# Two-layer decoder step on eight cores: memory keys between the loads, the first mixer reordered with the sample's memory attention in slots, and the causal mask as a matmul

### What is the reference?

```
for layer l in (0, 1):
    z = rmsnorm(h, g_mix[l]) @ w_in[l]              # 512 token columns | 512 memory-query columns
    if l == 0:  tok = pool_mix(z_tok)               # trailing means over 2, 4, 8, 16 tokens, minus the
                                                    # token, per group of 128 channels, then w_pool, scale
    if l == 1:  tok = causal attention (8 heads of 64) with a forget bias, over the shared K/V
    qm  = rmsnorm(z_mem per head of 128)
    mo  = softmax(qm @ mem_k[l]^T / sqrt(128)) @ mem_v[l]   # 4 heads, 256 memory rows
    h   = h + concat(tok, mo) @ w_out[l]
    h   = h + swiglu(rmsnorm(h), w_gu[l], w_down[l])        # inner width 2816
    after layer 0: shared K/V and log-forget values are projected from h
```

### Which lines change?

1. **Loads and memory keys.** LOADS begins with the memory, then the sample, then the prompt. After the first three loads PE runs the norm of the memory, then four more loads, and from there each unit of the memory keys is cut in two, memory_project (the 16 matmuls) and memory_keys (the transposes), with four loads (or, for the last, the norm of tile 4) between the halves. The memory's outputs get buffers of their own (mout, in the area of xn), so they no longer pass through stg.
2. **No barrier.** w0in gets an SBUF area that nothing else holds before it, and everything else of the mixer lies behind it. POOL issues w0in right behind w_mkv, w0out when the values of unit (0, 1) are projected, wpl when those of (1, 1) are.
3. **First mixer.** Tile 4: in_proj and pooling, but no memory attention and no out_proj yet. For tiles 0 to 3: in_proj, then the memory attention of the prompt with the pooled mean of group h made by DVE ahead of head h's product (pool_mean), then the four w_pool matmuls (pooled), then the norm of the next tile, then one slot0, then out_proj. After each head of the memory attention all engines run a slot0 too: 5, 5, 5 and 4 slots in the four tiles.
4. **slot0** s holds values and denominators of sequence s-2, the transposes of s, and the scores of s-1. Keys, transposed keys, values and probabilities have two buffers each; DVE makes all copies to mksT0 and takes a reciprocal in place of ACT's ln and exp. POOL issues the values of s and the keys of s+2 in its slot s, two of them between its pooled sums of a tile (ahead of groups 1 and 2), the rest behind them. out_proj of tile 4 comes after the last head of tile 3.
5. **Mask.** On a diagonal block PE adds, after the scores, a matmul of the identity by a 128x128 matrix later_b that is 0 where the key is not later than the query and -1e9 elsewhere, into the same bank; exp then gives 0. POOL's mask is gone, and L860 waits for the exp alone.

The core of the diff:

```diff
-    LOADS = [("x", i, t) for i in range(NT) for t in range(TILES[i][1] // 128)] + [("m", 0), ("m", 1)]
+    LOADS = [("m", 0), ("m", 1), ("x", 4, 0)] + [("x", i, t) for i in range(4) for t in range(4)]
...
+        load(LOADS[0:3])
         w.wait_ge(*T.at("cb", 0))
         norm(("mem",))
+        load(LOADS[3:7])
+        for u in range(4):
+            memory_project(*UNITS[u])
+            if u < 3:
+                load(LOADS[7 + 4 * u:11 + 4 * u])
+            else:
+                norm(("mix", 0, 4))
+            memory_keys(*UNITS[u])
-        fence(e, w, "pe", 0)
...
+        in_proj(0, 4, w0in)
+        norm(("mix", 0, 0))
+        for i in range(4):
+            in_proj(0, i, w0in)
+            if i == 0:
+                pooled(4)
...
+            mem_scores(0, i, 0)
+            mem_prompt(0, i)
+            pooled(i)
+            if i < 3:
+                norm(("mix", 0, i + 1))
+                slot0()
+            else:
...
+                out_proj(0, 4)
                 norm(("ffn", 0, 4))
                 norm(("ffn", 0, 0))
             out_proj(0, i)
...
-                e.matmul(bk[:, nq0:512], lhsT=KTp[kc // 4][hp, c, ...], rhs=qT[hp, c, nq0:512],
-                         start=True, stop=True).then_inc(*B.full(key))
+                diagonal = kc >= 4 * J
+                mm = e.matmul(bk[:, nq0:512], lhsT=KTp[kc // 4][hp, c, ...], rhs=qT[hp, c, nq0:512],
+                              start=True, stop=not diagonal, skip_group_check=True)
+                if diagonal:
+                    w.wait_ge(*T.at("later", 0))
+                    mm = e.matmul(bk[:, nq0:nq0 + 128], lhsT=ident_b, rhs=later_b[:, :], start=False, stop=True, ...)
+                mm.then_inc(*B.full(key))
...
+        def slot0():                                   # POOL
+            s = count["slot0"]
+            count["slot0"] += 1
+            if s < STEPS0:
+                if s >= 2:
+                    w.wait_ge(*B.filled(("mns", s - 2)))
+                load0(mvs0, cmv, "mvs", s)
+            if s + 2 < STEPS0:
+                w.wait_ge(*B.filled(("mt", s)))
+                load0(mks0, cmk, "mks", s + 2)
...
         load_sq("wmkv1", wmkv[1], w_mkv[1])
-        fence(e, w, "pool", 0)
         load_sq("w0in", w0in, w_in[0])
+        w.wait_ge(*B.filled(("mvb", 0, 1)))
         load_sq("w0out", w0out, w_out[0])
+        w.wait_ge(*B.filled(("mvb", 1, 1)))
...
-            mask(*blocks[0])
-            mask(*blocks[1])
             for k in range(len(blocks)):
-                if k + 2 < len(blocks):
-                    mask(*blocks[k + 2])
                 if k % 4 == 3:
                     slot()
```

More of the change, by code:

```diff
@@ L254, in build_program @@
     kb16 = sb("kb16", [128, 512], BF16, a)
-    a = [R0]
-    w0in = sb("w0in", [128, 8, D], BF16, a)
+    mout = {}
+    for l in range(2):
+        a = [place["xn3"] if l == 0 else place["xn1"]]
+        for mc in range(2):
+            for kv in "vk":
+                mout[(kv, l, mc)] = sb("mout%s%d%d" % (kv, l, mc), [128, 512], F32, a)
+    a = [R0 + 16384]
     w0out = sb("w0out", [128, 8, D], BF16, a)
@@ L671, in ffn, with load @@
             hook(NT)
-        w.wait_ge(T.sem("cst"), 16)
-        for ld in LOADS:
-            s = stg_t(("ld", ld))
-            w.wait_ge(*stg_in(("ld", ld)))
-            for half in range(2):
-                key = ("ld", ld, half)
+        def load(lds):
+            for ld in lds:
+                s = stg_t(("ld", ld))
+                w.wait_ge(*stg_in(("ld", ld)))
+                for half in range(2):
+                    key = ("ld", ld, half)
+                    bk = B.take(WIDE, key)
+                    w.wait_ge(*B.empty(key))
+                    for j in range(4):
+                        kk = half * 4 + j
+                        tr = e.transpose(bk[:, j * 128:(j + 1) * 128], s[:, kk * 128:(kk + 1) * 128], ident)
+                    tr.then_inc(*B.full(key))
@@ L719, in pe, with pooled @@
             tr.then_inc(*B.full(key))
-        for i in TILE_ORDER:
+        def pooled(i):
             n = TILES[i][1]
-            norm(("mix", 0, i))
-            in_proj(0, i, w0in)
             w.wait_ge(T.sem("wpl"), 16)
@@ L1073, in act, with projected @@
+        load(LOADS[0:3])
+        norm(("mem",))
+        load(LOADS[3:7])
+        for u in range(4):
+            memory_project(u)
+            if u < 3:
+                load(LOADS[7 + 4 * u:11 + 4 * u])
+            else:
+                norm(("mix", 0, 4))
+            memory_keys(u)
+        def projected(i):
             n = TILES[i][1]
-            norm(("mix", 0, i), B.filled(("op", 0, TILE_ORDER[k - 2], 7)) if k >= 2 else None)
             for c in range(8):
@@ L1093, in act @@
                 e.activation(out=CAT[(0, i)][:, g, 0:n], in_=B.t(key)[:, 0:n], func=AF.Identity, scale=vcol(V_PSC + g)).then_inc(*B.drain(key))
-            if i == 4:
+        projected(4)
+        norm(("mix", 0, 0))
+        for i in range(4):
+            projected(i)
+            if i == 0:
+                pooled(4)
                 for hb in range(2):
@@ L1417, in dve @@
+        e.memset(zes[:, :, :, :], 0.0).then_inc(*T.inc("zes0", 0))
+        load(LOADS[0:3])
+        memory_norm(0)
+        load(LOADS[3:7])
+        for u in range(4):
+            memory_project(u)
+            if u < 3:
+                load(LOADS[7 + 4 * u:11 + 4 * u])
+            memory_keys(u)
+            if u == 3:
+                norm(("mix", 0, 4))
+        w.wait_ge(*B.filled(("mvb", 1, 1)))
         e.memset(zte[:, :, :], 0.0).then_inc(*T.inc("zte0", 0))
-        e.memset(zes[:, :, :, :], 0.0).then_inc(*T.inc("zes0", 0))
@@ new lines, in dve @@
+        projected(4)
+        for g in range(4):
+            pool_mean(4, g)
+        for g in range(4):
+            e.tensor_copy(out=zst[:, g, :].rearrange("p (b j) -> p b j", b=BPC), in_=zes[:, g, :, 9:24]).then_inc(*T.inc("zst", g))
+        norm(("mix", 0, 0))
+        for i in range(4):
+            projected(i)
+            mem_prompt(0, i)
+            if i == 3:
+                w.wait_ge(*B.filled(("zs", 1)))
+                e.tensor_copy(out=zst[:, :, 0:15], in_=zte[:, :, 513:528]).then_inc(*T.inc("tail", 3))
+            else:
+                w.wait_ge(*T.at("y", (i, 3)))
+                e.tensor_copy(out=zte[:, :, 0:16], in_=zte[:, :, 512:528]).then_inc(*T.inc("tail", i))
+            if i < 3:
+                norm(("mix", 0, i + 1))
+                slot0()
+            else:
+                out_proj(0, 4)
```

527 lines of the change are left out of this document (264 added, 263 removed).

### What does the profiler show before the change?

The page is one execution under the profiler, slowest core; times in us unless marked ns, Lnnn a source line. Parts: engine busy times, 40 slices in busy tenths (PEclk is TensorE's granted clock), DMA queues, the critical chain, the costliest instruction groups (busy, mean ns, idle before and its releaser), DMA issues.

```text
span 2671.5 us, 43446 instructions; the slowest of 8 cores (2648.4 to 2671.5 us)
## 1 busy us (share of the span) xinstructions
PE 2149.8 (80%) x15144; PEld 1122.7 (42%) x15144; DVE 980.5 (37%) x1945; ACT 763.6 (29%) x1567; POOL 457.2 (17%) x582
## 2 busy tenths in 40 slices
PE   4433666699999998666676787898799899999998
PEld 3122222244444443333334354455355544444445
DVE  1311333354324445444433323223322344433445
ACT  1212433340111011322234343444454441111012
POOL 0012000200000001121224252344244200000000
PEclk9655778799999999666675857656755799999999
DMA  8166000232133105354465364466666342123103
GB/s 216 56 104 87 1 0 1 32 55 37 21 48 48 25 1 89 59 92 90 90 112 81 57 90 72 67 95 97 85 101 97 57 64 32 23 41 48 24 1 135
DMA packets 130346, 168.90 MB, mean 63 GB/s; under 512 B 12140, under 2 KB 73708, under 8 KB 130139
## 3 DMA queue, kind: packets, MB, share of 16 engines
q0 software_dynamic: 115328, 134.39, 35.0%
q1 hardware_dynamic: 14811, 31.74, 3.3%
HBM read 278.90 MB, written 20.51 MB: 112 GB/s over the span
## 4 chain that ended last, share of the span: by engine, by line
PE 66%; issue 10%; ACT 9%; DVE 7%; DMA 5%; POOL 2%; ACTq 0%; DVEq 0%; SPq 0%; POOLq 0%; another core or an unknown queue 0%
PE bank L652 24%; PE bank L668 12%; PE bank L631 4%; PE bank L443 4%; PE bank L778 4%; PE bank L840 3%; PE bank L584 3%; PE bank L860 3%; DMA mks<-cmk 2%; DMA stg<-xp 2%; PE bank L421 2%; ACT PT L1188 2%; PE bank L552 2%; ACT rstd L930 1%; ACT xn L941 1%
## 5 line engine op out<-in xcount | busy, mean ns | idle before, releaser
L652 PE MATMUL bank<-xn,wgu 128*128 128x512 bf16 (+1 forms) x3520 | 654.1, 348 | 2.7 <-DVE xn L1229 2.5
L652 PEld LDWEIGHTS bank<-xn,wgu 128*128 128x128 bf16 x3520 | 316.4, 98 | 337.2 <-issue 6.6
L1282 DVE TENSOR_TENSOR hT<-bank,hT 128x512 f32<-128x512 f32 (+1 forms) x560 | 327.5, 607 | 118.4 <-PE bank L631 60.1
L1039 ACT ACTIVATE sg<-bank 128x512 f32<-128x512 f32 (+1 forms) x220 | 117.0, 533 | 800.5 <-PE bank L652 797.4
L668 PE MATMUL bank<-aT,wdn 128*128 128x512 bf16 (+1 forms) x1760 | 329.4, 348 | 1.2 <-DVE hT L1282 0.8
L1371 DVE TENSOR_TENSOR aT<-bank,sg 128x512 bf16<-128x512 f32 (+1 forms) x220 | 134.0, 611 | 483.9 <-PE bank L652 482.7
L668 PEld LDWEIGHTS bank<-aT,wdn 128*128 128x128 bf16 x1760 | 157.4, 98 | 169.6 <-issue 6.9
L1698 POOL DMA_INDIRECT Vr<-cv,idx x128 | 123.0, 961 | 491.5 <-PE bank L555 238.8
L1188 ACT ACTIVATE PT<-bank,biasJ 128x512 bf16<-128x512 f32 (+1 forms) x320 | 186.8, 617 | 61.2 <-PE bank L840 29.2
L1313 DVE COPY KTg<-bank 128x1024 bf16<-128x1024 bf16 x144 | 99.1, 688 | 264.1 <-PE bank L584 259.4
L840 PE MATMUL bank<-qT,KTp 64*128 64x512 bf16 (+1 forms) x320 | 171.5, 541 | 0.1
(11 more groups left out here) (235 smaller groups left out, 2219.6 us busy)
## 6 DMA issues: line engine op xcount, KB each, us to landing
wgu<-w_gu POOLq DMA_DIRECT2D x44, 512.0 KB, 8.6
wdn<-w_down POOLq DMA_DIRECT2D x10, 1024.0 KB, 14.7
stg<-xp SPq DMA_DIRECT2D x16, 512.0 KB
y_p<-stg SPq DMA_DIRECT2D x16, 512.0 KB
wmkv<-w_mkv POOLq DMA_DIRECT2D x4, 1024.0 KB, 33.5
mks<-cmk POOLq DMA_DIRECT2D x16, 256.0 KB, 4.2
mvs<-cmv POOLq DMA_DIRECT2D x16, 256.0 KB, 4.3
vrp<-stg SPq DMA_DIRECT2D x16, 256.0 KB
```

What stands on the lines that cost most here:

```text
L652: mm = e.matmul(bk[:, 0:n], lhsT=wgu[s][:, kk, half, jj * 128:(jj + 1) * 128], rhs=xn[i][:, kk, :], start=kk == 0, stop=kk == 7)
L1282: e.tensor_tensor(out=hT[i][:, c, :], in0=B.t(key)[:, 0:n], in1=hT[i][:, c, :], op=ALU.add).then_inc(*B.drain(key))
```

### How fast was the old version?

| | us |
|---|---|
| median of 3 runs | 2669.36 (2669.11 to 2681.46) |
| the profiled execution | 2673.76 |
| its span, slowest core (core 0) | 2671.5 |
| the other cores' spans | 2648.4 to 2671.1 |
| granted TensorE clock, mean of each core | 0.804 to 0.808 |
| PE busy | 2149.8 |
| DVE, ACT, POOL busy | 980.5, 763.6, 457.2 |

### What happened to the run time?

Faster: a run takes 6.3% less time than it did.

| | before | after |
|---|---|---|
| median, us | 2670.55 (2669.11 to 2681.46, 4 runs) | 2505.22 (2497.66 to 2509.03, 4 runs) |
| the profiled execution | 2673.76 | 2497.66 |
| its span, slowest core | 2671.5 (core 0) | 2496.1 (core 5) |
| granted clock of the cores | 0.804 to 0.808 | 0.823 to 0.829 |

The ratio is 0.9369, 95% interval 0.9334 to 0.9404: 165 us faster. In some executions the cores of one die are granted a lower clock than the others and take longer; the times here leave those out. The forecast was 2490; the result is 15 above it, inside the range. L numbers from here on are lines of the changed kernel, whose `in_proj` is L452, the score product L875, the mask matmul L879 and the values' product L896.

A forecast was written before the change was run, and what follows sets the result against it. Bounds before the FFN: DMA engines 0.90 busy in the first 60 us, then PE waiting for key loads in the sample's memory attention. Terms 45 + 105.1 + 4.5 + 5.2 + 19.6 = 179.4 off 2673.8 gave 2494, about 2490 as median; range 2450 to 2530.

The forecast's parts named there:

- A: Start of the sample's in_proj: from 149.0 to 104 us, last piece at 84.1; gain 45 us, bounds 36 to 58.
- the bound of 9 us: Start of the sample's in_proj: gain 9 us less if w0out's 17.7 us fall wholly on the loads' side at half share.
- B: The sample's memory attention leaves the path before tile 0's in_proj; gain 105.1 us.
- C: Tiles 0 to 2 of the first mixer: 201.0 us become 196.5, tiles of 62.4 after the first; gain 4.5 us.
- D: Tile 3 to the end of the first mixer: 74.6 us become 69.4; gain 5.2 us.
- The ring: Per tile, PE's slot, POOL's issues and sums, and DVE's work set the pace of heads, slots and pooling: 21.8 us.
- E: Mask on diagonal blocks: POOL's 36.1 us wait goes, 128 matmuls cost 16.5; gain 19.6 us.
- choice between trace and rule: Mask matmuls: assumed from the trace that no weight load is added; by the skill's rule the result is 13 us higher.
- Loads not slowed: Rival at the start: w0in's transfer doesn't slow the loads, 13 us more gained, 2477 us; chance 0.15.
- The mask's wait only changing its name: Rival on diagonal blocks: PE waits for ACT or the slot's pieces instead, matmuls on top, 2526 us; chance 0.15.
- A landing for each slot: Rival in the first mixer: POOL issues late behind the sums, 16 waits of 4.7 us, 2565 us; chance 0.08.
- The ring that turns far slower: Rival in tiles 0 to 3: POOL's issue ahead of the sums holds each slot, 16 x 17.6 us, 2772 us; chance 0.02.

The follow-up runs named there:

- a1: Changed kernel with only the issue of layer 0's output weights moved, behind the fourth memory unit's values; median 2494.01 us, ratio 0.9347.
- the split: Changed kernel with each group of four loads cut in two around the memory unit's keys; median 2496.05 us, ratio 0.9376.
- a3: Changed kernel with both layer 0's output weights issued later and each group of four loads cut around the keys; median 2492.56 us, ratio 0.9315.
- c2: Changed kernel with the sample's memory attention of layer 0 left out of the computation; median 2482.24 us, ratio 0.9241.
- c4: Changed kernel with the next tile's norm inside the output projection on TensorE, VectorE adding four column blocks first; median 2501.13 us, ratio 0.9373.
- the two experiments: Changed kernel with the mask back on GpSimd, 2515.09 us (0.9416), and changed kernel with each mask matmul issued twice, 2512.21 us (0.9393).

### Why was the prediction right, and where it wasn't?

**A failed, in the time of the last piece.** "I keep 3.68 us to the end: ... 84.1" came as 99.4 on the profiled core and 96.4 by the median, and the in_proj at 118 (mean of the medians 115.5) is beyond the 115 that I had named as wrong for this step. The sum left w0out no share on the loads' side; I had it as the bound of 9 us, and a1 measured 7.5. The 5 to 6 us that are left (89.4 and 90.0 against 84.1) are open. "PE's memory projects in between cost nothing, because three pieces in flight cover 11 us and a project takes 5.9" has a flaw: the project doesn't stand alone. PE waits about 3 us for the keys ahead of it, then projects for 5 to 6, nothing is transposed from 60.1 to 68.7, and no load is issued from 60.2 to 69.8. But 8.6 us are still less than the 11, and when the split broke these stops up (a3 against a1), the last piece came no earlier, so what they cost isn't shown. The split gained 5 us behind the last piece instead: these are the terms "keys of unit 2 (3.5)" and "transposes (0.6)", which it takes from there. That a3 starts at 103.1, next to the forecast's 104, is luck: a later last piece and a shorter way from it.

**B was right:** 106.7 against 105.1, and no wait for a key load lies between the sample's in_proj and tile 0's. "Near 126" was missed by A's 14 us alone.

**C and D were right in their mechanism and a little too dear.** 191.5 against 196.5, with tiles of 61.6 and 61.5 us against 62.4. Tile 0 took 68.4 against 71.7. The ring was 21.5 us from the last rstd (226.3) to ACT's last piece behind the pooling's product (247.8), against 21.8. c2 showed that the slots make up 7 us of a tile's 61; c4, that of the norm, given 4.7, at most 3.0 could be saved. D, 8.9 against 5.2, wasn't taken apart.

**E was right in kind, its size too large.** The profiled cores give 13.2 against 19.6; the cores that agree give 670.1 - 657.6 = 12.5; putting the mask back gives 17.1. The wait that goes was oversized, 36.1: it is 27.4 on the cores that agree and 28.8 on the profiled ones, as ACT's exps are waited for more than before (11.5 against 8.3, and 16.5 against 9.2 on the profiled cores). "That exp is what is late next" stood in the prediction, but with no price. The matmuls, 16.5 by 128 times 0.13, cost 10 to 12 us by the two experiments. Measured from the kernel before they would cost 27.4 - 12.5 = 14.9. Between the two lie 4.3 us: the kernel with the mask back takes 674.7 where the kernel before takes 670.4, with the same waits and 3.8 us more of PE's busy time (570.3 against 566.5). Of these 2.3 are in the output projection's products, 398 ns each against 383, and nothing shows why.

Its choice between trace and rule was tested as well. At 0.078 to 0.095 us for a matmul of 128 columns and its weight load together there is no room for 0.10 us of load on top. The Trainium skill (TensorE: Matmul & The Clock Gate, "The mechanism") lets a weight load overlap running matmuls only in other row groups, by which an estimated 13 us would have come on top; the trace doesn't agree for these blocks.

**The parts that no step had:** 9.0 us between the mixer and the first score product, and 2.9 lost behind the last product. By the median core the first is 11.4 with D in it, so 6 beyond D's forecast. The granted clock in the last hundred microseconds ahead of the scores is 0.76 after and 0.74 before, which fits, but no run tests it. These two parts together hide some of A's miss: without them the span's gain is 169.3.

**How near the sum came is in part luck.** Against the profiled executions, for which it was made, it is off by 4.0 us: 179.4 against 175.4. A's 14.0 and E's 6.4 too much were made up by B's 1.6, C's 5.0 and D's 3.7 too little and by the 9.0 ahead of the scores, less the 2.9 behind them. And the changed kernel's profiled execution, 2497.66, is the fastest of its four, 8 us under their median, while that of the kernel before is 3 us above its own: the two profiled executions differ by 176 us, the medians by 165.

**The rivals.** Loads not slowed: the opposite came. The mask's wait only changing its name: 7.3 of the 36.1 us did, on the profiled cores, 28.8 did not. A landing for each slot: not in this order of GpSimd's program, but with four issues of a tile put behind the sums (c1) landings are waited for, in the place that the rival named, though by 7 us a tile and not by 4.7 us a slot. The ring that turns far slower: POOL's longest wait in tiles 1 and 2 was 19.3 us, for its turn and not in the ring.

### What carries over to other kernels?

Where a stage waits for a last piece, ask of each piece of work on which side of that landing it stands: the keys of unit 2, put ahead of the last two pieces, gave 5 us although the pieces came no earlier. And look at both parts of a start time, the last landing and the way from it; one number alone let an error of 6 us and one of 7 us cancel here (a3). A weight load that is needed 80 us later takes its time from whatever loads beside it: issue it by its use, not by its place in the program (7.5 us here). When work is moved on one engine, move it in every engine's program in which it stands, and ask which of them empties the bank that comes next in the rotation: the same norm, moved on TensorE alone, cost 20 us, and moved on VectorE too it saved 7.

### What did the hardware show that I had not expected?

A matmul of 128 columns behind another into the same bank added 0.078 us to the stretch and 0.087 us to TensorE's busy time (granted clock 0.63 there), although its row gives 314 ns and eight transposes of the same shape took 1.03 us. The durations of pipelined matmuls are no prices; the stretch with and without them is.

The same weights were 17.9 to 28.1 us in flight beside the loads of x, and 10.4 to 17.5 us when they went later. The engines' share was 0.71 to 1.05 in the first case and 0.94 from issue to landing in the second (97.3 to 114.8), so the share alone doesn't tell how long a transfer takes.
